# Eight of sixteen input tiles turned by transposing DMAs instead of TensorE

## The chip, the cores and the metric

The kernel runs on all 8 cores of one Trainium2 chip, one sequence of the batch on each core, with no traffic between cores. The metric is the device time of the slowest core in microseconds. Engines by their short names: PE is TensorE's matmul, PEld its weight load, DVE is VectorE, ACT is ScalarE, POOL is GpSimd, SP is SyncE, which here only issues DMAs.

## What is computed

Two decoder layers over x of 2048 tokens by 2048 channels. The change lies in the first step of layer 0, the norm before the mixer and the input projection:

```python
def rms_norm(x, g):
    xf = x.astype(jnp.float32)
    y = xf * lax.rsqrt(jnp.mean(xf * xf, axis=-1, keepdims=True) + EPS)
    return (y * g.astype(jnp.float32)).astype(x.dtype)

h = rms_norm(x, ln_pre_even[i])
p = h @ w_in                                  # (B,S,EVEN_IN)
q, k, v, u, g = jnp.split(p, ...)             # attention, pooling, gate
...                                           # attention and pooling give a, po
y = jnp.concatenate([a, po], axis=-1) * jax.nn.silu(g)
x = x + rms_norm(y @ w_out, ln_post_even[i])
...                                           # layer 1 alike, with convolutions
```

## The kernel before

The sequence is cut into 16 tiles of 128 tokens, taken from the last to the first: the n-th tile handled is rows 15 - n of x. All engines run programs written out by hand, one after another in program order, and wait on semaphores.

The first stage makes R0, the normalised input turned so that channels lie on partitions (128 x 16 blocks x 2048 tokens, bf16), and projects it. For each tile n:

- SP loads x into one of seven buffers xt[n % 7] (`x_load`). From n = 7 on, a load waits until VectorE is done with the tile seven before it (`xn_done`).
- ACT takes the sum of squares and a square root (`square`, L717 and L719).
- DVE takes the reciprocal and multiplies x by it and by the gain row gpre into a bf16 tile xn[n % 2] (`normed`, L933).
- PE turns xn with 16 matmuls against an identity, eight for each of two PSUM banks (`turn_tile`, L442).
- DVE copies both banks into the tile's columns of R0 (`evict_half`, L939).

Between the tiles PE projects (`proj`, L430): the gate weights come in four blocks of 512 columns, each of four column chunks cc, and a projection is 16 matmuls of 128 x 512 that give one chunk for 512 tokens, which is one group of four tiles (tg 3 is tiles n = 0 to 3, tg 0 is n = 12 to 15). In tiles 4 to 7 PE does tg 3 in quarters, as the quarters of the first weight block (`wg0`) arrive; behind each of tiles 8 to 15 stands one whole projection of the first block, four of tg 2 and then four of tg 1; tg 0 follows when all tiles are turned. ACT evicts each projection with a SiLU into R1 (`gate`, L703). ACT handles the gates of tg 3 at its step n = 8 and those of tg 2 at n = 12, ahead of the squares of the tiles that follow. Then come blocks 1 and 2 of the gate weights, 32 projections, and then the attention stage.

POOL issues the weight loads, which cast f32 to bf16: four quarters of block 0 at the start, four of block 1 (`wg1`) as x tiles 11 to 14 arrive or have arrived, and block 2 behind the last projection of block 0.

Two places elsewhere use transposing DMAs already: the attention stage turns 128 x 512 tiles (L1452, 224 times), and the output projection of layer 0 turns the 16 tiles of layer 1's normalised input (L1474), each 128 x 2048, into R1:

```python
Q.dma_start(out=R1[:, :, (15 - n) * 128:(16 - n) * 128], in_=xn1[n % 2][:],
            transpose=True).then_inc(h1_in[n % 2], 16)
```

The functions that the change touches, and what calls them:

Of the kernel before, what the change touches and what calls it, by code (L numbers as in the profile page):

```python
# [86 lines left out]
GS_OF = (0, 1, 2, 0, 1, 2, 0, 1)  # L87
ORDER1 = list(range(8, 16)) + list(range(8))
# [21 lines left out]
def plan_fills():  # L110
# [11 lines left out]
    for n in range(16):  # L122
        f.add(("tr", n, 0), 0)
        f.add(("tr", n, 1), 1)
        if n == 4:
            for cc in range(4):
                f.add(("g", 0, cc, 3), g0_bank(cc, 3))
        if n >= 8:
            cc, tg = n % 4, 4 - n // 4
            f.add(("g", 0, cc, tg), g0_bank(cc, tg))  # L130
# [84 lines left out]
def build():  # L215
# [24 lines left out]
    with ExitStack() as st:  # L240
# [57 lines left out]
        xn = [place("xn", [128, 2048], BF16, 65536 + 4096 * j) for j in range(2)]  # L298
        sqd = place("sqd", [128, 2048], BF16, 73728)
# [82 lines left out]
        sq_done, std_done, rcp_done, xn_done = sem("sq_done"), sem("std_done"), sem("rcp_done"), sem("xn_done")  # L382
        h1_in = sems("h1_in", 2)
# [40 lines left out]
        def tensor_program():  # L424
# [34 lines left out]
            for n in range(16):  # L459
                T.wait_ge(xn_done, n + 1)  # L460
                turn_tile(("tr", n), xn[n % 2])
                if 4 <= n < 8:
                    p = n - 4
                    T.wait_ge(wg0_in[p], 16)
                    if p == 0:
                        wait_turned(("tr", 3))
                    for cc in range(4):
                        proj(("g", 0, cc, 3), wg[0], cc * 128, R0, 3, range(4 * p, 4 * p + 4))
                if n >= 8:
                    cc, tg = n % 4, 4 - n // 4  # L470
                    if cc == 0:
                        wait_turned(("tr", n - 1))
                    proj(("g", 0, cc, tg), wg[0], cc * 128, R0, tg)
            wait_turned(("tr", 15))
# [436 lines left out]
        def vector_program():  # L911
# [8 lines left out]
            def normed(n):  # L920
# [9 lines left out]
                if n >= 2:  # L930
                    b, f, d = FL["tr", n - 2, 1]
                    V.wait_ge(full[b], f)
                V.scalar_tensor_tensor(out=xn[n % 2][:], in0=xt[n % 7][:], scalar=r, in1=gpre[:], op0=MUL,  # L933
# [9 lines left out]
            for n in range(16):  # L943
                if n + 1 < 16 and n != 3:
                    normed(n + 1)
                evict_half(("tr", n), 0, R0, 15 - n)
                evict_half(("tr", n), 1, R0, 15 - n)
# [474 lines left out]
        def sync_program():  # L1422
# [15 lines left out]
            for n in range(9):  # L1438
                Q.wait_ge(xn_done, n + 1)
                x_load(n + 7)  # L1440
# [185 lines left out]
```

## Time and profile before

| | |
|---|---|
| median of 3 runs | 2173.82 us |
| lowest | 2172.74 us |
| profiled execution, span of its slowest core (core 4) | 2171.4 us |
| PE busy | 2114.1 us, 97% |
| DVE busy | 971.4 us, 45% |
| ACT busy | 624.1 us, 29% |
| POOL busy | 609.4 us, 28% |
| DMA engines, first 80 us | full nearly throughout (0.93 to 1.00 in the stretches 0 to 40, 40 to 60, 60 to 80 us) |

The span runs from the first to the last instruction of the slowest core; the time of an execution lies a little above it, here 2.4 us between the span and the median of the runs, and the profiled execution's own time is not given apart from these. The third run took 2584.02 us and is not compared with. Busy shares are averages over very different stages: PE at 97% over the whole says that it is nearly always the engine that sets the pace, and a stage in which it is not has to be looked for in the stretch itself.

### The profile page before, as it was taken

The page shows a single profiled execution, that of the slowest core. Times are in us where ns is not written, and L with a number is a line of the kernel's source. Part 1 is how long each engine was busy: PE and PEld are TensorE (multiplying, and loading weights), DVE is VectorE, ACT ScalarE, POOL GpSimd, SP SyncE. Part 2 cuts the span into 40 slices and gives each one's busy share as a digit, 9 for nine tenths or more (in the row PEclk, how much of TensorE's full clock was granted, in tenths as well). Part 3 has the DMA queues.
Part 4 walks back from the last instruction along what each step waited for, and adds up shares of the span by engine and source line. Part 5 has one row for each costly group of instructions (what it writes and reads, how often), then busy time and mean ns, then how long its engine had stood idle before and what let it go on. Part 6 is the DMA issues. An engine that isn't in the chain of part 4 may idle for free.

```text
span 2171.4 us, 35256 instructions; the slowest of 8 cores (2164.6 to 2171.4 us)
## 1 busy us (share of the span) xinstructions
PE 2114.1 (97%) x12232; PEld 1098.1 (51%) x12460; DVE 971.4 (45%) x1158; ACT 624.1 (29%) x1234; POOL 609.4 (28%) x651
## 2 busy tenths in 40 slices
PE   5999999999999999999999999999999999999998
PEld 3544566666666444444445555544444444444443
DVE  5500177777777687444433232266422222222222
ACT  4511255555554311233322222333000000012221
POOL 0000166666666401233323333400000000003333
PEclk9999999999999999999999999999999999999999
DMA  9442066667676528766661313263422222463444
GB/s 269 124 68 30 16 87 91 94 96 93 87 97 97 86 46 126 175 194 194 194 147 39 78 39 78 54 132 83 81 39 39 39 40 39 78 117 139 152 151 160
DMA packets 203982, 216.61 MB, mean 100 GB/s; under 512 B 162337, under 2 KB 173089, under 8 KB 190241
## 3 DMA queue, kind: packets, MB, share of 16 engines
q1 hardware_dynamic: 180674, 142.52, 27.2%
q0 software_dynamic: 23136, 71.83, 21.2%
q8 instruction: 104, 1.70, 0.3%
q14 instruction: 68, 0.56, 0.1%
HBM read 198.04 MB, written 33.55 MB: 107 GB/s over the span
## 4 chain that ended last, share of the span: by engine, by line
PE 92%; DMA 4%; issue 1%; POOL 1%; DVE 1%; ACT 1%; SPq 0%; POOLq 0%; DVEq 0%; ACTq 0%
PE ps L430 58%; PE ps L694 10%; PE ps L621 9%; PE ps L509 5%; PE ps L640 3%; PE ps L554 2%; PE ps L523 2%; DMA ATt<-At 2%; PE ps L532 1%; PE ps L581 1%; DMA wg<-w0g 1%; PE ps L442 1%; DMA xq<-x 1%; DMA R<-xn 0%; SPq L1452 0%
## 5 line engine op out<-in xcount | busy, mean ns | idle before, releaser
L430 PE MATMUL ps<-R,w1s 128*128 128x512 bf16 x2008 | 440.1, 379 | 2.1
L1271 POOL TENSOR_TENSOR At<-Cr 128x512 bf16<-128x512 f32 (+3 forms) x320 | 289.3, 914 | 272.4 <-DVE Cr L972 234.5
L430 PE MATMUL ps<-R,wg 128*128 128x512 bf16 x1500 | 333.4, 379 | 2.0 <-issue 0.2
L430 PEld LDWEIGHTS ps<-R,w1s 128*128 128x128 bf16 x2048 | 200.4, 98 | 241.6
L430 PE MATMUL ps<-R,wh 128*128 128x512 bf16 x1005 | 250.4, 379 | 1.2
L430 PEld LDWEIGHTS ps<-R,wg 128*128 128x128 bf16 x1536 | 149.5, 98 | 176.3 <-issue 2.1
L430 PE MATMUL ps<-R,w1c 128*128 128x512 bf16 x1000 | 221.8, 379 | 3.3 <-DMA R<-xn 1.9
L972 DVE TENSOR_TENSOR_SCAN Cr<-ps,Cr,msk 128x512 f32<-128x512 f32 (+2 forms) x192 | 207.9, 1083 | 31.5 <-ACT ps L769 10.3
L769 ACT ACTIVATE ps<-ps 128x512 f32<-128x512 f32 (+3 forms) x320 | 164.9, 520 | 152.8 <-PE ps L523 120.7
L972 DVE TENSOR_TENSOR_SCAN Cr<-ps,msk 128x512 f32<-128x512 f32 (+3 forms) x128 | 143.1, 1119 | 107.6 <-ACT ps L769 88.4
L621 PE MATMUL ps<-R,R 128*128 128x512 bf16 x753 | 167.7, 379 | 0.8
L430 PEld LDWEIGHTS ps<-R,w1c 128*128 128x128 bf16 x1024 | 98.7, 98 | 123.5 <-issue 7.2
L430 PEld LDWEIGHTS ps<-R,wh 128*128 128x128 bf16 x1024 | 97.1, 98 | 91.7 <-issue 0.3
L509 PE MATMUL ps<-wh,R 128*128 128x128 bf16 x2048 | 129.3, 219 | 0.8
L1418 POOL TENSOR_TENSOR xr<-xr,tmp 128x512 f32<-128x512 f32 x62 | 76.8, 1271 | 174.9 <-DVE tmp L1211 139.7
L509 PEld LDWEIGHTS ps<-wh,R 128*128 128x128 bf16 x2048 | 120.6, 98 | 6.3
L1332 POOL TENSOR_TENSOR xr<-xr,tmp 128x512 f32<-128x512 f32 x64 | 79.1, 1269 | 150.5 <-DMA xr<-x 105.8
L621 PEld LDWEIGHTS ps<-R,R 128*128 128x128 bf16 x768 | 75.2, 98 | 90.6
L554 PE MATMUL ps<-ATt,Vt 128*128 128x128 bf16 x1088 | 111.7, 219 | 2.2 <-DMA ATt<-At 2.0
L694 PE MATMUL ps<-wo,Ry 128*128 128x512 bf16 x502 | 112.4, 379 | 0.5
L694 PE MATMUL ps<-R,Ry 128*128 128x512 bf16 x501 | 112.4, 379 | 0.6
L430 PE MATMUL ps<-R,wu 128*128 128x512 bf16 x501 | 112.0, 379 | 0.7 <-issue 0.2
(132 smaller groups left out, 1985.7 us busy)
## 6 DMA issues: line engine op xcount, KB each, us to landing
xr<-x SPq DMA_DIRECT2D x16, 1024.0 KB, 8.0
x1s<-xr SPq DMA_DIRECT2D x16, 1024.0 KB, 5.1
w1s<-w1s POOLq DMA_DIRECT2D x8, 2048.0 KB, 14.8
xr<-x1s SPq DMA_DIRECT2D x16, 1024.0 KB, 7.2
out<-xr SPq DMA_DIRECT2D x15, 1024.0 KB, 4.8
wh<-w0h POOLq DMA_DIRECT2D x32, 384.0 KB, 6.1
xt<-x SPq DMA_DIRECT2D x8, 1024.0 KB, 15.3
xq<-x SPq DMA_DIRECT2D x8, 1024.0 KB, 17.6
```

The costliest lines, as they stand in the source:

```text
L430: ins = T.matmul(banks[b], lhsT=w[:, dc, c0:c0 + 128], rhs=src[:, dc, tg * 512:(tg + 1) * 512], start=(dc == 0), stop=(dc == 15))
L509: ins = T.matmul(banks[b][:, part * 128:(part + 1) * 128], lhsT=R0[:, dc, tb * 128:(tb + 1) * 128], rhs=w[:, dc, 256:384], start=(dc == 0) ...
L523: T.matmul(banks[b][:, 0:n], lhsT=qT[P][:, q0:q0 + 128], rhs=kT[P][:, i0:i0 + n], start=True, stop=True).then_inc(full[b], 1)
L554: ins = T.matmul(banks[bv][:, co:co + 128], lhsT=Vt[P][:, b0 + j, :], rhs=at[:, j * 128:(j + 1) * 128], start=(s["first"] and j == 0), sto ...
L621: ins = T.matmul(banks[b], lhsT=y0(fc, i * 128, (i + 1) * 128), rhs=wo0(dg, fc), start=(fc == 0), stop=(fc == 15))
L640: ins = T.matmul(banks[b], lhsT=w[:, du * 128:(du + 1) * 128].bitcast(F32R), rhs=z[:, du:du + 512].bitcast(F32R), start=(du == 0), stop=(d ...
L694: ins = T.matmul(banks[b], lhsT=y1(fi, i * 128, (i + 1) * 128), rhs=wo1(dg, ORDER1[fi]), start=(fi == 0), stop=(fi == 15))
L769: A.activation(out=banks[b][:, 0:n], in_=banks[b][:, 0:n], func=AF.Sigmoid, scale=-QSCALE).then_inc(sig_done, 1)
L972: V.tensor_tensor_scan(out=C[:, 512 * c + 1:512 * c + 1 + n], data0=banks[b][:, 0:n], data1=m[:, 0:n], initial=C[:, 512 * c:512 * c + 1] i ...
L1271: G.tensor_tensor(out=At[t % 5][:, 0:n], in0=C[:, 512 * c:512 * c + n], in1=C[:, 512 * c + 1:512 * c + 1 + n], op=SUB).then_inc(sub_done, 1)
L1332: G.tensor_tensor(out=xr0[n % 2][:, sl], in0=xr0[n % 2][:, sl], in1=tmp0[dg % 2][:], op=ADD).then_inc(add_done, 1)
L1418: G.tensor_tensor(out=xr1[n % 3][:, sl], in0=xr1[n % 3][:, sl], in1=tmp1[dg % 2][:], op=ADD).then_inc(padd_done, 1)
```

## The change

Tiles 8 to 15 are no longer turned by PE. SP issues one transposing DMA for each, straight from the normalised tile into R0, as soon as DVE has written the tile. The 16 identity matmuls and the two evictions of each of these tiles go, and two semaphores (`h0_in`) take their place: one counts the landings of tiles 8 to 11, the other those of 12 to 15, 64 each. PE waits for the first ahead of tg 1 and for the second ahead of tg 0. There are six buffers for normalised tiles in place of two; the four new ones (xe) lie in the part of R1 that the gates of block 1 fill later. Tiles 8 and 9 use the two old buffers, 10 to 13 the new ones, 14 and 15 the old ones again, and DVE therefore waits for the landing of tiles 8 to 11 ahead of writing tile 14.

```diff
+XN_OF = (0, 1) * 5 + (2, 3, 4, 5, 0, 1)
...
     for n in range(16):
-        f.add(("tr", n, 0), 0)
-        f.add(("tr", n, 1), 1)
+        if n < 8:
+            f.add(("tr", n, 0), 0)
+            f.add(("tr", n, 1), 1)
...
+        xn += [nc.alloc_sbuf_tensor_at("xe%d" % j, [128, 2048], BF16, offset=R1o + 16384 + 4096 * j) for j in range(4)]
...
+        h0_in = sems("h0_in", 2)
...
             for n in range(16):
-                T.wait_ge(xn_done, n + 1)
-                turn_tile(("tr", n), xn[n % 2])
+                if n < 8:
+                    T.wait_ge(xn_done, n + 1)
+                    turn_tile(("tr", n), xn[n % 2])
...
                 if n >= 8:
                     cc, tg = n % 4, 4 - n // 4
-                    if cc == 0:
-                        wait_turned(("tr", n - 1))
+                    if n == 8:
+                        wait_turned(("tr", 7))
+                    if n == 12:
+                        T.wait_ge(h0_in[0], 64)
                     proj(("g", 0, cc, tg), wg[0], cc * 128, R0, tg)
-            wait_turned(("tr", 15))
+            T.wait_ge(h0_in[1], 64)
...
-                if n >= 2:
+                if 2 <= n < 10:
                     b, f, d = FL["tr", n - 2, 1]
                     V.wait_ge(full[b], f)
-                V.scalar_tensor_tensor(out=xn[n % 2][:], in0=xt[n % 7][:], scalar=r, in1=gpre[:], op0=MUL,
+                if n >= 14:
+                    V.wait_ge(h0_in[0], 64)
+                V.scalar_tensor_tensor(out=xn[XN_OF[n]][:], in0=xt[n % 7][:], scalar=r, in1=gpre[:], op0=MUL,
                                        op1=MUL).then_inc(xn_done, 1)
...
-                evict_half(("tr", n), 0, R0, 15 - n)
-                evict_half(("tr", n), 1, R0, 15 - n)
+                if n < 8:
+                    evict_half(("tr", n), 0, R0, 15 - n)
+                    evict_half(("tr", n), 1, R0, 15 - n)
...
-            for n in range(9):
+            for n in range(16):
                 Q.wait_ge(xn_done, n + 1)
-                x_load(n + 7)
+                if n < 9:
+                    x_load(n + 7)
+                if n >= 8:
+                    Q.dma_start(out=R0[:, :, (15 - n) * 128:(16 - n) * 128], in_=xn[XN_OF[n]][:],
+                                transpose=True).then_inc(h0_in[n // 12], 16)
```

On PE, at tile 8 of the first stage, this stood before (xn is the normalised tile, R the turned input, wg the weights; drained_N is the count of bank N's evictions):

```order
L442 MATMUL ps<-identb,xn_64 128x128 [waits xn_done,drained_0]
L442 MATMUL ps<-identb,xn_64 128x128 x7
L442 MATMUL ps<-identb,xn_64 128x128 [waits drained_1]
L442 MATMUL ps<-identb,xn_64 128x128 x7
L430 MATMUL ps<-R_47,wg_54 128x512 [waits drained_0,drained_1,drained_6]
L430 MATMUL ps<-R_47,wg_54 128x512 x15
```

And this stands there now, up to the first projection of the third group:

```order
L434 MATMUL ps<-R_47,wg_54 128x512 [waits drained_0,drained_1,drained_6]
L434 MATMUL ps<-R_47,wg_54 128x512 x15
L434 MATMUL ps<-R_47,wg_54 128x512 [waits drained_7]
L434 MATMUL ps<-R_47,wg_54 128x512 x15
L434 MATMUL ps<-R_47,wg_54 128x512 [waits drained_2]
L434 MATMUL ps<-R_47,wg_54 128x512 x15
L434 MATMUL ps<-R_47,wg_54 128x512 [waits drained_3]
L434 MATMUL ps<-R_47,wg_54 128x512 x15
L434 MATMUL ps<-R_47,wg_54 128x512 [waits h0_in_0,drained_4]
L434 MATMUL ps<-R_47,wg_54 128x512 x15
```

The four projections of tg 2 now follow each other directly, and the fifth waits for DMAs (h0_in_0) where each waited for turned tiles.

On SP, at the end of the x loads of the first stage, this stood before (xt and xq are the x buffers, mst the attention mask; the last row belongs to attention):

```order
L1424 DMA xq_62<-x 128x2048 [waits xn_done]
L1424 DMA xt_56<-x 128x2048 [waits xn_done]
L1424 DMA xt_57<-x 128x2048 [waits xn_done]
L1424 DMA mst_91<-cst 128x128 [waits sq_done]
L1452 DMA_TRANSPOSE ATt_82<-At_77 128x4x128 [waits sub_done]
```

And now:

```order
L1434 DMA xt_57<-x 128x2048 [waits xn_done]
L1453 DMA_TRANSPOSE R_47<-xn_64 128x16x128
L1453 DMA_TRANSPOSE R_47<-xn_65 128x16x128 [waits xn_done]
L1453 DMA_TRANSPOSE R_47<-xe_66 128x16x128 [waits xn_done]
L1453 DMA_TRANSPOSE R_47<-xe_67 128x16x128 [waits xn_done]
L1453 DMA_TRANSPOSE R_47<-xe_68 128x16x128 [waits xn_done]
L1453 DMA_TRANSPOSE R_47<-xe_69 128x16x128 [waits xn_done]
L1453 DMA_TRANSPOSE R_47<-xn_64 128x16x128 [waits xn_done]
L1453 DMA_TRANSPOSE R_47<-xn_65 128x16x128 [waits xn_done]
L1434 DMA mst_95<-cst 128x128 [waits sq_done]
```

All eight transposes stand behind the last load of x on SP's queue and ahead of the load of the attention mask. The line numbers of the profile below are those of the kernel before.

## Rows read from the trace of the kernel before

**Rows 1.** The page's first line: the span of the slowest core.
```profile
span 2171.4 us, 35256 instructions; the slowest of 8 cores (2164.6 to 2171.4 us)
```

**Rows 2.** Chain of work that ended last, shares of the span by engine.
```profile
PE 92%; DMA 4%; issue 1%; POOL 1%; DVE 1%; ACT 1%; SPq 0%; POOLq 0%; DVEq 0%; ACTq 0%
```

**Rows 3.** Busy us by stretch: PE, PEld, DVE, ACT, POOL; granted clock, DMA share, GB/s.
```profile
56.00:60.00 4.00, 3.95 (x31) 2.32 (x31) 3.83 (x5) 3.99 (x7) 0.53 (x1) 1.00 1.01 348
...
80.00:84.00 4.00, 4.00 (x29) 2.10 (x27) 3.83 (x5) 3.53 (x6) 0.00 (x0) 1.00 0.13 27
...
92.00:96.00 4.00, 3.95 (x20) 1.78 (x19) 0.00 (x0) 0.79 (x2) 0.00 (x0) 1.00 0.00 0
```

**Rows 4.** Timeline from tile 8 on: start, us, engine, line, operation, count.
```profile
57.32 1.06 PE L442 MATMUL ps<-identb,xn 128*128 128x128 bf16 x16
...
58.43 3.40 PE L430 MATMUL ps<-R,wg 128*128 128x512 bf16 x15
...
61.67 1.06 PE L442 MATMUL ps<-identb,xn 128*128 128x128 bf16 x16
...
88.64 21.53 PE L430 MATMUL ps<-R,wg 128*128 128x512 bf16 x97
...
95.81 0.60 ACT L703 ACTIVATE R<-ps 128x512 bf16<-128x512 f32 x1 [2.86 <-PE ps L430]
99.26 0.60 ACT L703 ACTIVATE R<-ps 128x512 bf16<-128x512 f32 x1 [2.85 <-PE ps L430]
```

**Rows 5.** The same timeline, DVE: the multiply of tile 11 and two evictions.
```profile
66.11 2.35 DVE L933 SCALAR_TENSOR_TENSOR xn<-xq,stat,gpre 128x2048 bf16<-128x2048 f32 x1 [0.17 <-DVE stat L924]
...
68.38 1.28 DVE L939 COPY R<-ps 128x1024 bf16<-128x1024 bf16 x2
```

**Rows 6.** The load of tile 15: issue on SP (ns; start us), and landing.
```profile
L1424 SPq DMA_DIRECT2D xt<-x x1: 328/328/328, 55.3 to 55.3; - x1
...
DMA to landing us min/median/max: 22.2/22.2/22.2
```

**Rows 7.** SP's issues around one transpose of layer 1's input.
```profile
939.03 0.33 SPq L1424 DMA_DIRECT2D xr<-x  x1
943.81 3.00 SPq L1474 DMA_TRANSPOSE R<-xn  x1
```

**Rows 8.** Landing of the load issued at 939.03 us.
```profile
DMA to landing us min/median/max: 7.6/7.6/7.6
```

**Rows 9.** Landing of the transpose issued at 943.81 us.
```profile
DMA to landing us min/median/max: 4.7/4.7/4.7
```

**Rows 10.** The stretch behind the landing of tile 15; columns as in rows 3.
```profile
77.50:82.00 4.50, 4.50 (x34) 2.55 (x33) 2.61 (x3) 4.35 (x6) 0.00 (x0) 1.00 0.48 91
```

**Rows 11.** All 16 transposes of that kind: issue in ns (min/median/max), and landing.
```profile
L1474 SPq DMA_TRANSPOSE R<-xn x16: 2962/3139/6893, 902.5 to 1108.7; - x16
...
DMA to landing us min/median/max: 4.5/5.1/9.0
```

**Rows 12.** Two stretches of the attention stage with transposes on SP's queue.
```profile
449.00:450.00 1.00, 1.00 (x8) 0.51 (x7) 1.00 (x2) 0.00 (x0) 0.65 (x2) 1.00 0.68 131
451.00:452.00 1.00, 1.00 (x10) 0.56 (x8) 0.90 (x2) 0.66 (x2) 0.54 (x2) 1.00 0.63 124
```

**Rows 13.** ACT: the last gate eviction of tg 2 and the square behind it.
```profile
74.97 0.60 ACT L703 ACTIVATE R<-ps 128x512 bf16<-128x512 f32 x1 [3.35 <-PE ps L430]
75.46 1.90 ACT L717 ACTIVATE sqd<-xt 128x2048 bf16<-128x2048 f32 x1
```

**Rows 14.** PE at tile 4, after an idle time (in brackets, with what ended it).
```profile
38.33 1.86 PE L442 MATMUL ps<-identb,xn 128*128 128x128 bf16 x16 [7.43 <-DVE xn L933]
40.42 3.95 PE L430 MATMUL ps<-R,wg 128*128 128x512 bf16 x15 [0.22 <-issue]
```

**Rows 15.** The stretch of 40 to 42 us; columns as in rows 3.
```profile
40.00:42.00 2.00, 1.78 (x7) 0.78 (x7) 1.13 (x2) 1.00 (x2) 0.00 (x0) 1.00 0.98 342
```

**Rows 16.** POOL's load of weight block 2, and what it waited for.
```profile
106.61 0.53 POOL L1229 DMA_DIRECT2D wg<-w0g  x1 [40.13 <-PE ps L430]
```

## The prediction

> **What bounds the kernel now.** I first read the spans of all cores: the slowest, whose execution is profiled, took 2171.4 us, the fastest 2164.6 [rows 1], so one core can be followed. The chain of work that ended last is TensorE for 92% of the span and DMA for 4% [rows 2]: whatever shifts TensorE's first stage shifts the end. Then I cut the first 100 us into stretches of 4 us [rows 3]. From about 40 us on TensorE has no gap, while the 16 DMA engines are full (1.01 at 56 us) and fall to 0.13 only at 80 us. The reader is to see two resources there, TensorE busy at every moment and the DMA engines with no room until the normalised tiles are nearly all made. The engine timeline shows what TensorE does there [rows 4]: for each tile from 8 to 15, 16 identity matmuls and then one projection of 16 matmuls, and the next tile's transposes begin 4.35 us after these (57.32 to 61.67 us). Projections alone come 3.45 us apart, as the ScalarE evictions behind them show (95.81 and 99.26 us). So a turned tile costs TensorE 0.9 us net (the 1.06 us of the row overlaps the projection behind it).
>
> **What the change takes away.** Eight tiles by 0.9 us are 7.1 us of TensorE, all on the path. With the tile times of [rows 4] the projections of the columns of tiles 4 to 7 (I call each four of them a column group) now run from 57.3 us to 57.3 + 4 x 3.45 = 71.1 us with nothing between. VectorE loses two evictions a tile, 1.28 us together, and keeps the normalising multiply of 2.35 us [rows 5]; that is 10 us off an engine that bounds nothing once TensorE no longer waits for it. It brings the tiles earlier by little, since they wait for x to arrive. I cost this at nothing.
>
> **What it adds, and where that stands.** The third column group may not begin before tiles 8 to 11 have landed, the fourth not before 12 to 15. What was a wait of TensorE on VectorE becomes a wait on the SP queue. That queue is the one that loads x, and the change puts the first transpose right behind the load of tile 15. That load is issued at 55.3 us and lands 22.2 us later, at 77.5 us [rows 6], on engines that are full all that time. So the decisive question is when a transpose that is issued at 56 to 70 us is done. Three numbers give it.
>
> First, order. In the last stage of layer 0 the same kind of transpose is issued 4.8 us behind a load of x on the same queue [rows 7]. The load lands 7.6 us after its issue, at 946.6 us [rows 8], and the transpose 4.7 us after its own, at 948.5 us [rows 9]: behind the load and close on it. I take it that a transpose waits for the loads ahead of it. Then nothing of tiles 8 to 11 moves before about 77.5 us.
>
> Second, what other work is left at that moment. The casting loads of the second weight block (POOL's queue) still run: from 77.5 to 82 us the engines are busy 0.48 of the time, which is 2.2 us of full engines [rows 10].
>
> Third, the price of a transpose. Sixteen of this shape took 4.5 to 9.0 us from issue to landing, median 5.1, with the issue itself some 3.1 us on SP [rows 11], but these overlap. What they hold the engines for shows in the attention stage, where transposes of 128x512 (a quarter of one of ours) move their 128 KB in about a microsecond: 131 KB at a share of 0.68, 124 KB at 0.63 [rows 12]. That is about 195 GB/s of full engines, so 512 KB hold them 2.7 us. Bounds: 1.5 us at the best rate that x loads show (348 GB/s in the stretch at 56 us [rows 3]), 5.1 us if the transposes do not overlap at all. I take 2.7 because it is measured on the same operation.
>
> The Trainium skill, page "Advanced Engine Details and Errata", section "X-Bar Transpose (TRN2)", says that transposing DMAs are as fast as regular ones, 350 to 400 GB/s. By that a tile would take an estimated 1.3 to 1.5 us and the wait below would be some 5 us shorter and the time some 2183 us. The 195 GB/s of [rows 12] speak against it.
>
> So tiles 8 to 11 have landed at 77.5 + 2.2 + 4 x 2.7 + 0.5 = 91.0 us; the 0.5 is an estimate for the landing itself, within the 1.9 us between the two landings in [rows 8, 9], most of which is transfer. TensorE, free at 71.1 us, waits 19.9 us.
>
> **After the wait.** Eight projections remain, 27.6 us. The fourth group's tiles should be covered. VectorE may not write tiles 14 and 15 before tiles 8 to 11 have landed, because it reuses their buffers. That puts tile 14 at 91.0 + 2.35 = 93.4 us and tile 15 at 96.1 us; behind VectorE's wait stands nothing but the attention mask. Four more transposes by 2.7 us end at about 102.3 us. The third group's projections run until about 106 us, so 4 us of cover are left; at 5.1 us a transpose the cover is gone and some 5 us are added. The squares of tiles 14 and 15 stand behind the gate evictions of the second group on ScalarE [rows 13], which come earlier than before; with 1.90 us each they end long before 91 us.
>
> A long wait also slows what follows it. After 7.4 us without work the 16 identity matmuls took 1.86 us in place of 1.06 and the first 15 matmuls of 512 columns recorded behind them 3.95 us [rows 14], against 3.40 us for as many in a warm stretch [rows 4]. The granted clock reads 1.00 (2.4 GHz) in that stretch [rows 15], so I price it by the durations: 0.8 + 0.55 = 1.4 us. A wait of 19.9 us is longer, but the pace can only fall to that once; bounds are 0 and about 3 us.
>
> **The sum.** Before, the first block of projections ends at 88.64 + 5 x 3.45 = 105.9 us [rows 4]. After: 91.0 + 27.6 + 1.4 = 120.0 us. The difference is 14.1 us. Nothing later takes it back: the next loads on POOL wait for this block's last projection [rows 16], so they move along, and TensorE then has four long stretches of weights that are already there. The span of 2171.4 us becomes 2185.5; the median of the runs shown is 2.4 us above the span, so the time is 2173.8 + 14.1 = **2187.9 us**, 0.65% more. A measurement of this kernel tells about 2%, some 43 us, from no change.
>
> **Rivals.**
> *Interleaved.* The transposes do not queue behind the loads but share the engines with them from 56 us on. For it: nothing in [rows 7 to 9] shows a strict order engine by engine. Then the third group starts in time or a few us late, but the engines' total work is the same. The load of tile 15 lands at about 77.5 + 10.8 = 88.3 us, and after it come its square (1.90), root and reciprocal (some 0.9), multiply (2.35) and its own transpose (5.1), 98.6 us. The fourth group, before at 92.1 us, starts 6.5 us late; with the slow restart that is about 2181 us.
>
> *Faster: free transposes.* If moving data inside the chip's own memory costs the loads nothing and overtakes them, tile 11's transpose, issued when its multiply ends at 68.5 us [rows 5], has landed 5.1 us later, at 73.6 us. Tile 15 is still loaded at 77.5 us, multiplied at 82.7 and turned at 87.8, just when the third group ends, and the block ends at 101.6 us, 4.3 us early: 2169.5 us. It decides if the third group starts before about 78.3 us (105.9 - 27.6). Against it: the share of 1.01 while x is loaded [rows 3].
>
> *Serial issue.* SP stands in each issue until the engines take the descriptors; the longest landing of [rows 11] is 9.0 us and its issue took 6.9. If all eight cost 6.9 us one after another behind 77.5 us, the third group starts at about 105 us and the fourth at 133: a block end at 147, 41 us late, 2215 us. Against it: the median issue takes 3.1 us [rows 11], and the casting loads that could slow them are over at 82 us.
>
> *No effect.* The transposes land in time, but TensorE is then held by something that this trace hides, so that the block ends where it did: 2173.8 us. The identity matmuls are gone from the order of instructions, so this takes two errors that cancel.
>
> The Trainium skill, page "DMA: Bandwidth & Descriptors", section "Queues, rings and completion order", says that each DMA engine consumes the descriptors of one ring in order and takes turns between rings packet by packet. By that rule the transposes stand behind the x loads and beside the casting loads, as in the forecast, and the interleaved rival loses weight; [rows 7 to 9] agree with it, but do not prove it.
>
> **How the numbers follow.** Forecast (queued behind the loads; with transposes between 1.5 and 5.1 us the third group starts between 86 and 101 us, so +9 to +24 us) 0.70; interleaved 0.13; free 0.06; serial issue 0.08; no effect 0.03. The range leaves out the faster end, the serial case and the slow tail of the forecast: 2178 to 2198. Only a serial case worse than priced passes 43 us, so slower by over 2% gets 0.03, faster 0.01, within 2% 0.96.
>
> **What would show it.** In the profile after: no identity matmuls behind tile 7; the second group without gaps from 57.3 to 71.1 us; TensorE idle until about 91 us, released by a DMA into R; the load of tile 15 still landing near 77.5 us and the first transpose soon after it; DMA share near 1 until about 90 us; the first matmuls after the wait at half pace; no second wait before the fourth group; the blocks behind it as long as before, only shifted. The forecast is wrong if the transposes land before the load of tile 15, if they take more than 5 us each, or if the loads of x themselves land later.

## The result and the profile after

The changed kernel takes 2190.0 us (median of 4 runs, the lowest 2188.1). Its ratio to the kernel before is 1.0074, 95% interval 1.0060 to 1.0088: about 16 us slower, 0.7%, against a forecast of 14.1 us and 2187.9 us. In some runs, of every kernel here, two or more cores ran at a lower granted clock and took longer, mostly by 20 us or more; where that hit many runs of a kernel I say that its time is unclear and read the spans of the other cores.

The slowest core of the profiled execution is now core 5. The page of after, its first line and the shares of the chain that ended last:

```profile
span 2187.0 us, 35181 instructions; the slowest of 8 cores (2178.8 to 2187.0 us)
...
PE 83%; DMA 8%; POOL 3%; SPq 2%; issue 1%; DVE 1%; ACT 1%; POOLq 0%; DVEq 0%; ACTq 0%
```

Against [rows 1, 2] the span has grown by 15.6 us. TensorE's share of the chain has fallen from 92 to 83%, but the first stage has little part in that: SP's transposes are 1.4% of the chain. On this core the chain now also runs through loads of x (5.6%) and POOL's additions (3.2%) in the output projection of layer 0, where TensorE has 0.6% (10.2% on this core before); on cores 0, 4, 6 and 7 TensorE still has 93 or 94%. The timeline of after on core 5 (start, us, engine, line, operation, count; in brackets the idle time and what ended it):

```profile
53.73 16.57 PE L434 MATMUL ps<-R,wg 128*128 128x512 bf16 x76
...
54.22 28.13 SPq L1453 DMA_TRANSPOSE R<-xn  x2
...
82.44 9.43 SPq L1453 DMA_TRANSPOSE R<-xe  x4
...
89.52 2.35 DVE L942 SCALAR_TENSOR_TENSOR xn<-xt,stat,gpre 128x2048 bf16<-128x2048 f32 x1 [14.61 <-DMA R<-xe]
...
89.68 35.62 PE L434 MATMUL ps<-R,wg 128*128 128x512 bf16 x152 [19.38 <-DMA R<-xe]
90.06 0.15 PEld L434 LDWEIGHTS ps<-R,wg 128*128 128x128 bf16 x1 [0.27 <-issue]
90.48 0.15 PEld L434 LDWEIGHTS ps<-R,wg 128*128 128x128 bf16 x1 [0.28 <-issue]
...
91.96 5.00 SPq L1453 DMA_TRANSPOSE R<-xn  x2
...
120.66 0.53 POOL L1239 DMA_DIRECT2D wg<-w0g  x1 [56.27 <-PE ps L434]
```

The reader is to see one long wait. TensorE runs out of work at 70.3 us, stands for 19.38 us until a DMA into R lands, and then works without a second wait: at the fourth group, some 16 us later, tiles 12 to 15 are there. POOL's next weight load, which stands behind the last projection of the block, is issued at 120.66 us; on this core it was 106.22 us before (the same row as [rows 16]). Over the eight cores that point moves from 106.94 to 120.46 us, by 13.5 us in the mean. The waits are 18.1 to 19.4 us on all cores.

When the transposes moved, the issues and landings on core 5 tell: first the load of tile 15, then all eight transposes (issue in ns, min/median/max, first and last start).

```profile
L1434 SPq DMA_DIRECT2D xt<-x x1: 327/327/327, 53.8 to 53.8; - x1
...
DMA to landing us min/median/max: 21.5/21.5/21.5
```

```profile
L1453 SPq DMA_TRANSPOSE R<-xn x4: 2399/3293/23953, 54.2 to 94.6; - x4
L1453 SPq DMA_TRANSPOSE R<-xe x4: 2135/2278/2467, 82.4 to 89.6; - x4
...
DMA to landing us min/median/max: 4.5/4.9/28.4
```

Tile 15 is there at 53.8 + 21.5 = 75.3 us. The transpose of tile 8, issued at 54.2 us, holds SP for 23.95 us and lands at 82.6 us, 28.4 us after its issue and 7.3 us behind the load. Tile 9's follows at 78.3 us and is issued in 4.08 us; those of tiles 10 to 13 are issued in 9.43 us, 2.36 us each; 512 KB in that time are 222 GB/s. Now the stretches around the wait (busy us of PE, PEld, DVE, ACT, POOL; granted clock; DMA share; GB/s):

```profile
72.00:76.00 4.00, 0.00 (x0) 0.00 (x0) 0.16 (x1) 3.08 (x5) 0.00 (x0) 0.83 1.23 146
76.00:80.00 4.00, 0.00 (x0) 0.00 (x0) 0.00 (x0) 1.78 (x3) 0.00 (x0) 0.50 1.08 184
...
84.00:88.00 4.00, 0.00 (x0) 0.00 (x0) 0.00 (x0) 0.00 (x0) 0.00 (x0) 0.50 1.15 215
...
92.00:96.00 4.00, 4.00 (x12) 1.46 (x11) 2.73 (x2) 0.00 (x0) 0.00 (x0) 0.61 1.14 209
96.00:100.00 4.00, 4.00 (x20) 1.86 (x19) 0.00 (x0) 2.38 (x3) 0.00 (x0) 1.00 0.86 162
```

Where before the engines fell to a share of 0.13 at 80 us [rows 3], they are now full until 96 us. The granted clock reads 0.83 in the first stretch of the wait and 0.50 (1.2 GHz) in the later ones, still 0.61 in the one after TensorE has resumed, and then 1.00: the weight loads of the timeline are 0.42 us apart (90.06, 90.48) and 12 matmuls fit into a stretch that holds 20 later.

The shift is passed on. The first transpose of attention on core 5 starts at 277.7 us (263.3 before), the last at 758.5 (745.3 before):

```profile
L1466 SPq DMA_TRANSPOSE ATt<-At x224: 1172/1175/3383, 277.7 to 758.5; - x112
```

### The profile page after: what moved, and what is told of

Same layout as the page of the kernel before. It is cut to its first block, busy times and chain, and to the rows that moved or that the text cites. A ratio compares the mean times of both kernels' runs of the same rounds, so it can differ in the third digit from the quotient of the medians.

```text
span 2187.0 us, 35181 instructions; the slowest of 8 cores (2178.8 to 2187.0 us)
## 1 busy us (share of the span) xinstructions
PE 2125.6 (97%) x12332; PEld 1092.3 (50%) x12332; DVE 960.3 (44%) x1142; ACT 623.0 (28%) x1234; POOL 609.8 (28%) x651
## 2 busy tenths in 40 slices
DMA packets 220621, 220.79 MB, mean 101 GB/s; under 512 B 178977, under 2 KB 189729, under 8 KB 206881
## 3 DMA queue, kind: packets, MB, share of 16 engines
q0 software_dynamic: 23136, 71.83, 20.8%
## 4 chain that ended last, share of the span: by engine, by line
PE 83%; DMA 8%; POOL 3%; SPq 2%; issue 1%; DVE 1%; ACT 1%; POOLq 0%; DVEq 0%; ACTq 0%
PE ps L434 58%; PE ps L701 10%; DMA xr<-x 6%; PE ps L516 5%; POOL xr L1342 3%; PE ps L647 3%; PE ps L561 3%; PE ps L530 3%; SPq L1453 1%; DMA xt<-x 1%; DMA wg<-w0g 1%; PE ps L628 1%; PE ps L588 1%; PE ps L539 1%; DMA R<-xn 0%
## 5 line engine op out<-in xcount | busy, mean ns | idle before, releaser
L1281 POOL TENSOR_TENSOR At<-Cr 128x512 bf16<-128x512 f32 (+3 forms) x320 | 289.3, 912 | 269.5 <-DVE Cr L982 255.5
L434 PE MATMUL ps<-R,wg 128*128 128x512 bf16 x1536 | 339.0, 382 | 19.4 <-DMA R<-xe 19.4
L434 PE MATMUL ps<-R,w1c 128*128 128x512 bf16 x1024 | 226.3, 381 | 2.7 <-DMA R<-xn 2.7
L982 DVE TENSOR_TENSOR_SCAN Cr<-ps,Cr,msk 128x512 f32<-128x512 f32 (+2 forms) x192 | 207.9, 1083 | 29.9 <-ACT ps L776 10.4
L982 DVE TENSOR_TENSOR_SCAN Cr<-ps,msk 128x512 f32<-128x512 f32 (+3 forms) x128 | 143.2, 1119 | 106.1 <-ACT ps L776 88.8
L1428 POOL TENSOR_TENSOR xr<-xr,tmp 128x512 f32<-128x512 f32 x62 | 76.7, 1268 | 175.0 <-DVE tmp L1221 122.6
L516 PEld LDWEIGHTS ps<-wh,R 128*128 128x128 bf16 x2048 | 120.6, 98 | 6.3
## 6 DMA issues: line engine op xcount, KB each, us to landing
xt<-x SPq DMA_DIRECT2D x8, 1024.0 KB, 14.3
```

The costliest lines, as they stand in the source:

```text
L434: ins = T.matmul(banks[b], lhsT=w[:, dc, c0:c0 + 128], rhs=src[:, dc, tg * 512:(tg + 1) * 512], start=(dc == 0), stop=(dc == 15))
L516: ins = T.matmul(banks[b][:, part * 128:(part + 1) * 128], lhsT=R0[:, dc, tb * 128:(tb + 1) * 128], rhs=w[:, dc, 256:384], start=(dc == 0) ...
L982: V.tensor_tensor_scan(out=C[:, 512 * c + 1:512 * c + 1 + n], data0=banks[b][:, 0:n], data1=m[:, 0:n], initial=C[:, 512 * c:512 * c + 1] i ...
L1281: G.tensor_tensor(out=At[t % 5][:, 0:n], in0=C[:, 512 * c:512 * c + n], in1=C[:, 512 * c + 1:512 * c + 1 + n], op=SUB).then_inc(sub_done, 1)
L1428: G.tensor_tensor(out=xr1[n % 3][:, sl], in0=xr1[n % 3][:, sl], in1=tmp1[dg % 2][:], op=ADD).then_inc(padd_done, 1)
```

## The experiments

My theory after the result was that of the prediction: the transposes stand in SP's queue behind the loads of x, then cost about 2.4 us each, and TensorE comes back at half pace. Rivals: the DMA engines, busy with other queues' loads, make them wait, and not the queue; the price of a transpose, not its place, does it; and the price is that of transposing itself.

**The half clock.** Eighty idle matmuls, whose results nobody uses, are to keep TensorE busy through the wait.

```diff
                     if n == 12:
+                        for k in range(80):
+                            T.matmul(banks[0], lhsT=wg[0][:, k % 16, 0:128], rhs=R0[:, k % 16, 1536:2048], start=True,
+                                     stop=True)
                         T.wait_ge(h0_in[0], 64)
```

> TensorE gets 80 extra matmuls of 128x512 into a free PSUM bank (results unused) between the second column group and its wait for tiles 8 to 11: 80 x 0.216 = 17.3 us inside a wait of 18 to 19.4 us. Theory (behind the wait the clock is granted at half, 1.2 GHz, until about 95 us, so that 12 or 13 matmuls take 0.427 in place of 0.216 us): granted clock 1.00 behind the wait, 2.6 us gained, 2187.4 us. Rival (the loss is the wait alone, the slow restart is hidden by something later, such as the tiles 12 to 15): 2190 us. A wait that itself moves would show transposes hindered by matmuls.

On core 5, the end of the wait and of the block (timeline), and one stretch (columns as above):

```profile
90.26 34.91 PE L434 MATMUL ps<-R,wg 128*128 128x512 bf16 x161 [2.07 <-DMA R<-xe]
...
118.59 0.53 POOL L1242 DMA_DIRECT2D wg<-w0g  x1 [54.13 <-PE ps L434]
```

```profile
92.00:96.00 4.00, 4.00 (x20) 1.85 (x19) 3.27 (x4) 1.88 (x2) 0.00 (x0) 1.00 1.14 211
```

The clock is 1.00 and 20 matmuls fit into the stretch. From the end of the wait to POOL's load the block takes 28.3 us in place of 31.0 on core 5 (118.59 - 90.26 against 120.66 - 89.68). It takes 28.3 us on six cores, against 29.6 to 31.0 us on the eight cores of after, so the restart costs 1.3 to 2.7 us. On cores 2 and 4 the wait outlasted the idle matmuls by 4.0 and 3.8 us, and the clock read 0.50 and 0.57 in the stretch of 92 to 96 us. The transposes of tiles 10 to 13 now take 9.6 to 11.2 us of SP (10.2 in the mean of the cores) instead of 9.4 to 9.9 (9.7), the wait ends about 1 us later in the mean, and the ratio is 1.0072 (1.0027 to 1.0116): no difference from after that this interval can tell. The clock's part is shown in the trace and not in the time.

**Place or price.** Tiles 8 to 11 are turned by TensorE as before, only 12 to 15 by DMA.

```diff
-        if n < 8:
+        if n < 12:
             f.add(("tr", n, 0), 0)
...
                     if n == 12:
-                        T.wait_ge(h0_in[0], 64)
+                        wait_turned(("tr", 11))
...
-                if n >= 8:
+                if n >= 12:
                     Q.dma_start(out=R0[:, :, (15 - n) * 128:(16 - n) * 128], in_=xn[XN_OF[n]][:],
                                 transpose=True).then_inc(h0_in[n // 12], 16)
...
```

> Only tiles 12 to 15 are turned by DMA, into the four extra buffers; tiles 8 to 11 go back to identity matmuls and evictions. Theory (the cost is one wait, set by the queue behind the last x load, not a price by tile): four transposes have landed at about 90.8 us where x tile 15 lands at 77.5, and TensorE, 3.5 us faster over tiles 12 to 15, wants them at 88.6 us: a wait of about 2 us, a net gain of 1 to 1.5 us on the kernel before, 2172.5 us. Rival (each tile that a DMA turns costs 2 us): half of the 16 us stays, 2182 us.

Core 4, the timeline at the fourth group:

```profile
89.36 20.88 PE L434 MATMUL ps<-R,wg 128*128 128x512 bf16 x94 [1.42 <-DMA R<-xe]
...
103.88 0.53 POOL L1237 DMA_DIRECT2D wg<-w0g  x1 [40.49 <-PE ps L434]
```

The waits are 0.5 to 2.3 us, the block ends at 104.8 us in the mean, 2.2 us earlier than before, and the ratio is 0.9978 (0.9950 to 1.0006). Four transposes that are needed late cost nothing that this interval can tell, where a fixed price for each tile would have left half of the 16 us. It is the place.

**What each costs.** The first four transposes are issued twice; the waits for them count 128 in place of 64.

```diff
...
+                if n == 12:
+                    Q.wait_ge(h0_in[0], 128)
+                if 8 <= n < 12:
+                    Q.dma_start(out=R0[:, :, (11 - n) * 128:(12 - n) * 128], in_=xn[XN_OF[n]][:],
+                                transpose=True).then_inc(h0_in[0], 16)
...
```

> Each of the transposes of tiles 8 to 11 is issued twice; the extra one goes into columns of the turned input that a later transpose overwrites, and the waits for these four tiles count eight landings; the transposes of tiles 12 to 15 start behind them. Theory (behind the last x load a transpose takes 2.4 us of a full queue, and the wait is as long as this queue): four more are 9.6 us, 2199.6 us, no second wait of more than 2 us before the fourth group. Rival (the transposes mostly wait for the loads and overlap, so their number hardly matters): 3 us or less, below 2193 us.

```profile
99.50 30.78 PE L434 MATMUL ps<-R,wg 128*128 128x512 bf16 x129 [29.26 <-DMA R<-xe]
...
130.61 0.53 POOL L1239 DMA_DIRECT2D wg<-w0g  x1 [65.98 <-PE ps L434]
```

This timeline of core 5 has the wait at 29.26 us and the block's end 10 us behind that of after (10.3 in the mean of the cores): 2.5 us for each additional transpose. The ratio is 1.0102 (1.0068 to 1.0136).

**Transposing or small pieces.** The same DMAs move the same bytes in pieces of 256 bytes, without transposing.

```diff
-                    Q.dma_start(out=R0[:, :, (15 - n) * 128:(16 - n) * 128], in_=xn[XN_OF[n]][:],
-                                transpose=True).then_inc(h0_in[n // 12], 16)
+                    Q.dma_start(out=R0[:, :, (15 - n) * 128:(16 - n) * 128], in_=xn[XN_OF[n]][:].rearrange("p (a b) -> p a b", a=16)
+                                ).then_inc(h0_in[n // 12], 16)
```

> The eight DMAs copy the normalised tiles into the same columns without transposing, in pieces of 256 bytes, so the projections of these columns take data that is not turned; queue, waits and bytes are the same. Theory (a part of the price is the transposing itself: 195 to 220 GB/s against 350 for x loads): the copies take 1.5 us each behind the x loads, the wait ends 3 to 4 us earlier, about 2186 us. Rival (pieces of 256 bytes cost the same turned or not): 2190 us.

Core 0, timeline:

```profile
54.49 24.85 SPq L1453 DMA_DIRECT2D R<-xn  x2
...
79.43 10.58 SPq L1453 DMA_DIRECT2D R<-xe  x4
...
89.95 10.34 PE L434 MATMUL ps<-R,wg 128*128 128x512 bf16 x36 [19.37 <-DMA R<-xe]
```

The wait (17.8 to 19.4 us on the cores) and the 10.58 us for four are near those of the transposes (18.1 to 19.4; 9.4 to 9.9). The pieces are the same, too: the pages count 162337 packets of under 512 bytes before, 178977 in after and 178849 here. So the price is not that of transposing. Whether the small pieces set it, or the way from the chip's own memory into itself, no run separates. The time is unclear (ratio 1.0145, 1.0059 to 1.0231); cores 0 to 5 took 2182.3 to 2190.4 us. The Trainium skill, "Advanced Engine Details and Errata", section "X-Bar Transpose (TRN2)", calls transposing DMAs as fast as regular ones: this run agrees, for regular ones in such pieces. Its 350 to 400 GB/s are not seen; 222 GB/s were measured, and the measurement decides.

**Queue or engines.** ScalarE issues the transposes of tiles 8 to 11 on its own queue, where nothing stands ahead of them; SP's transposes wait until they are done.

```diff
+                if 8 <= n < 12:
+                    A.wait_ge(xn_done, n + 1)
+                    A.dma_start(out=R0[:, :, (15 - n) * 128:(16 - n) * 128], in_=xn[XN_OF[n]][:],
+                                transpose=True).then_inc(h0_in[0], 16)
...
-                if n >= 8:
+                if n == 12:
+                    Q.wait_ge(h0_in[0], 64)
+                if n >= 12:
```

> The transposes of tiles 8 to 11 are issued by ScalarE on its own queue, each behind the square of the tile after it; those of 12 to 15 stay on SP and wait for the first four to land. Theory (a transpose waits for the x loads because it stands behind them in the same queue): the first transpose lands well ahead of x tile 15, within 10 us of its issue at about 58 us, TensorE's first wait ends at 75 to 82 us, x tile 15 lands some 8 us later than 75 us, and a second wait ahead of the fourth group appears: 2178 to 2184 us. Rival (the engines are simply full, so it does not matter on which queue a transpose stands): the first wait ends at 88 us or later, 2190 us or more.

Core 0: the first two issues on ScalarE (timeline), the landing of the first, then the load of tile 15 and its landing.

```profile
57.64 1.82 ACTq L741 DMA_TRANSPOSE R<-xn  x1
...
61.80 20.80 ACTq L741 DMA_TRANSPOSE R<-xn  x1
```

```profile
DMA to landing us min/median/max: 25.2/25.2/25.2
```

```profile
L1438 SPq DMA_DIRECT2D xt<-x x1: 327/327/327, 54.1 to 54.1; - x1
...
DMA to landing us min/median/max: 22.6/22.6/22.6
```

With an empty queue of its own, tile 8's transpose lands 25.2 us after its issue, at 82.8 us, behind the load of tile 15 (76.7 us) as in after. So the order in the queue, which was my theory, is not the whole cause. What happens in between stands in the DMA records, by queue: packets, MB, share of the 16 engines. First core 0 of this run from 62 to 72 us, where q0 has POOL's casting loads, q1 the x loads on SP and q10 ScalarE's transposes; then core 5 of after from 76 to 80 us, where q1 has SP's transposes.

```profile
q0 software_dynamic: 224, 0.85, 51.7%
q1 hardware_dynamic: 216, 1.60, 46.7%
q10 hardware_dynamic: 217, 0.06, 2.7%
```

```profile
q0 software_dynamic: 187, 0.65, 87.9%
q1 hardware_dynamic: 348, 0.09, 19.6%
```

The reader is to see counts that are nearly equal, and bytes that are not. In the first stretch the three queues move 224, 216 and 217 packets, but a packet is some 3.8 KB in a casting load, 7.4 KB in an x load and 0.26 KB in a transpose. So the transposes move 0.06 MB in 10 us, and in after 0.09 MB in 4 us beside the casting loads alone. The order in the queue counts as well: on core 5 of after the trace has the first packet of a transpose at 71.5 us (70.5 to 72.0 on the cores), as the x loads ahead of it run out (their last large packet starts at 73.9 us), and here at 62.0 us.

TensorE's wait is even longer, 21.3 to 23.0 us: ScalarE stands 20.8 us in its second issue, and those of tiles 10 and 11 follow only at 84.9 and 89.1 us. The spans of cores 0 to 3 are 2184.1 to 2188.5 us, and the time is unclear (1.0105, 1.0047 to 1.0163). The Trainium skill, "DMA: Bandwidth & Descriptors", "Rules for kernel authors", says that spreading DMAs over issuing engines gains no bandwidth, as all run on the same 16 engines; the 25.2 us agree. The Trainium skill, "DMA: Bandwidth & Descriptors", "Queues, rings and completion order", has each DMA engine take turns between queues, packet by packet; the counts of 224, 216 and 217 agree.

**Which load is in the way.** The casting loads of weight block 1 wait until the first, or until all, transposes have landed.

```diff
-                G.wait_ge(x_in_s[n % 7], 32)
+                G.wait_ge(h0_in[0], 64)
```

> GpSimd's four loads of weight block 1 wait for tiles 8 to 11 to be turned in place of x tiles 11 to 14, so the x loads and the first transposes have the DMA engines to themselves. Theory (transposes stand behind the x loads on SP's queue, and these share full engines with the casting loads): x tile 15 lands at about 70.5 us in place of 75 to 77.5, the first transpose needs no more than 5 us behind it, TensorE's wait ends at about 81 to 82 us in place of 90.5 and the time is 2181 to 2182 us; block 1 of the weights then lands at about 105 us, ahead of its need at 112. Rival (the transposes are held up by SP's issue or by their own pace, whatever else runs): the wait ends where it did, 2190 us.

```diff
-                G.wait_ge(x_in_s[n % 7], 32)
+                G.wait_ge(h0_in[1], 64)
```

> The loads of weight block 1 wait until tiles 12 to 15 are turned too. Theory (transposes beside casting loads are slow: with the loads released at 78 us one transpose stood 15.6 us in its issue; alone they take 2.4 us each): first wait ends at 78 us as in the run with the loads released there, no second wait before the fourth group, block 0 ends at about 107 us, the weights land from 96 to 108 us and TensorE takes the quarters as they come: 2174 to 2177 us, level with the kernel before or a little above it. Rival (the second wait of that run came from the transposes' own queue or from VectorE's wait for buffers): it stays, 2185 us.

Timeline of core 1 with the loads behind the first four, then the issues on core 5:

```profile
77.94 16.48 PE L434 MATMUL ps<-R,wg 128*128 128x512 bf16 x64 [6.76 <-DMA R<-xe]
...
101.19 29.09 PE L434 MATMUL ps<-R,wg 128*128 128x512 bf16 x121 [6.77 <-DMA R<-xn]
```

```profile
L1453 SPq DMA_TRANSPOSE R<-xe x4: 2306/2572/15628, 71.0 to 78.7; - x4
```

And core 1 with the loads behind all eight:

```profile
78.90 51.37 PE L434 MATMUL ps<-R,wg 128*128 128x512 bf16 x226 [6.74 <-DMA R<-xe]
```

Without casting loads beside them the x loads land earlier (tile 15 at 68.2 us on core 1) and tile 8's transpose 1.9 us behind that, not 7.3 as on core 5 of after (1.8 to 1.9 and 7.0 to 8.2 on the cores). The first wait shrinks to 5.6 to 8.0 us. In the first form the casting loads then meet the transposes of tiles 13 to 15 and do the same to them: an issue of 15.6 us and a second wait of 6.4 to 8.8 us, and the time is unclear (1.0096, 1.0051 to 1.0142), its four lowest runs took 2184.3 to 2186.6 us. In the second form there is one wait; on cores 0 to 5 it is 6.3 to 7.5 us, and the block ends at 108.3 to 110.2 us. These cores took 2170.5 to 2177.8 us, the time is unclear (1.0066, 1.0010 to 1.0122). So the casting loads, on POOL's queue, hold back the transposes on SP's.

**The x loads alone.** Both edits together: ScalarE's queue, and no casting loads.

> As the run with the transposes of tiles 8 to 11 on ScalarE's queue, and the casting loads of weight block 1 wait until tiles 12 to 15 are turned: only x loads (SP's queue) compete with the first transposes (ScalarE's). In the run before, the first transpose landed 25 us after its issue although nothing stood ahead of it in its queue. Theory A (a transpose in a queue of its own still gets next to nothing while another queue keeps the engines full, whichever it is): it lands when the last x load does, 68 to 71 us, 10 to 13 us after its issue. Theory B (the casting loads of GpSimd's queue starve it, the x loads do not): it lands within 6 to 7 us, at about 65 us, ahead of x tile 15.

Core 0, in the same order as above:

```profile
58.70 1.73 ACTq L741 DMA_TRANSPOSE R<-xn  x1
```

```profile
DMA to landing us min/median/max: 12.0/12.0/12.0
```

```profile
L1438 SPq DMA_DIRECT2D xt<-x x1: 328/328/328, 54.9 to 54.9; - x1
...
DMA to landing us min/median/max: 14.1/14.1/14.1
```

The transpose lands at 70.7 us, tile 15 at 69.0 us: again close behind the last x load, with nothing ahead of it in its queue. From 60 to 68 us its queue moved 553 packets with 0.14 MB, that of the x loads 345 with 2.46 MB. TensorE's first wait is 9.2 to 10.4 us on the cores. The ratio is 1.0030 (1.0017 to 1.0044).

**The loads held back.** Tiles 14 and 15 are loaded behind the transpose of tile 11, the casting loads last.

```diff
-                G.wait_ge(x_in_s[n % 7], 32)
+                G.wait_ge(h0_in[1], 64)
...
-                if n < 9:
+                if n < 7:
                     x_load(n + 7)
...
+                if n == 11:
+                    x_load(14)
+                    x_load(15)
```

> The x loads of tiles 14 and 15 are issued behind the transpose of tile 11 in place of ahead of that of tile 8, and the casting loads wait until tiles 12 to 15 are turned. Theory (the transposes get the engines when the loads issued before them are through, so fewer loads ahead bring them forward): x tile 13 lands at about 62 us, tiles 8 to 11 have landed at 73 to 74 us, TensorE's first wait falls from 19 to 2 or 3 us without half clock, a second wait of 1 to 3 us for tile 15, block 0 ends at about 102 us: 4 us less than the kernel before, ratio 0.998. Rival (the wait is set by the total of the transfers, in whatever order): the second wait takes what the first gives, block 0 ends at 107 us or later, ratio 1.000 or more.

```profile
72.08 13.97 PE L434 MATMUL ps<-R,wg 128*128 128x512 bf16 x64 [0.88 <-DMA R<-xe]
...
79.66 1.91 ACT L724 ACTIVATE sqd<-xt 128x2048 bf16<-128x2048 f32 x1 [0.39 <-DMA xt<-x]
...
82.48 2.35 DVE L942 SCALAR_TENSOR_TENSOR xn<-xt,stat,gpre 128x2048 bf16<-128x2048 f32 x1 [0.17 <-DVE stat L931]
...
89.85 40.48 PE L434 MATMUL ps<-R,wg 128*128 128x512 bf16 x179 [3.79 <-DMA R<-xn]
```

On core 2 (timeline) the first wait is all but gone, 0.88 us, and 3.79 us come ahead of the fourth group. What ends that wait is tile 15, which is now loaded late: its square starts at 79.66 us, its multiply ends at 84.8 us, and its transpose, issued at 85.1 us, lands 4.6 us later. The block ends at 106.1 to 109.5 us on cores 2, 3, 6 and 7, where 102 was hoped for. The time is unclear (1.0075, 1.0032 to 1.0117), its four lowest runs took 2172.7 to 2176.3 us: the wait moved, and nothing sure was won.

**Other work in the wait.** Block 1's projections of tiles 0 to 7 are put ahead of block 0's third and fourth group; `h0_in` counts tiles 8 to 13 and 14, 15. A control has the same order with all tiles turned by TensorE.

```diff
...
+            for tg in (1, 0):
+                T.wait_ge(h0_in[1 - tg], (32, 96)[tg])
+                for cc in range(4):
+                    proj(("g", 0, cc, tg), wg[0], cc * 128, R0, tg)
...
```

> All eight tiles stay with the DMAs; TensorE does the eight projections of weight block 1 for the first two column groups (tiles 0 to 7) between the second group of block 0 and the groups that need tiles 8 to 15: 27.6 us of work where it waited 18 to 19 us. One landing count holds tiles 8 to 13, the other 14 and 15; ScalarE waits for the first ahead of block 1's gates, which overwrite the extra buffers. Theory (the loss is only the wait for the queue, and the 7.1 us of identity matmuls are truly saved once something covers it): no wait of TensorE on a transposing DMA, no half clock, and 7 us less than the kernel before: a ratio of 0.9968, some 2166 us. Rival (the transposes also cost elsewhere, by slowing the loads of weight block 1, or the 7 us were never on the path): 2173 us or more, with TensorE waiting for weights.

> The same kernel as the run with the new order and all eight DMAs, again, beside the control on the same chip. Theory: 7 us less than the kernel before and than the control, ratio 0.997 (2166 to 2167 us); the interval of the run before, 0.990 to 0.998, was wide. Rival: level with the control.

> A control without transposing DMAs: the kernel before with block 1's projections of tiles 0 to 7 done ahead of block 0's projections of tiles 8 to 15, all tiles turned by TensorE. Theory (in the run with this order and the DMAs the gain is the identity matmuls that left TensorE): nothing gained, ratio 1.000, TensorE busy without a gap. Rival (the new order itself is what gains, by relaxing waits): ratio 0.996 to 0.997 as in that run.

Core 2 of the second run of the new order: timeline, and two stretches.

```profile
54.38 85.97 PE L429 MATMUL ps<-R,wg 128*128 128x512 bf16 x396
```

```profile
70.00:80.00 10.00, 10.00 (x47) 4.35 (x46) 2.77 (x4) 8.38 (x12) 0.00 (x0) 1.00 1.20 141
80.00:90.00 10.00, 10.00 (x48) 4.57 (x47) 0.00 (x0) 0.00 (x0) 0.00 (x0) 1.00 1.17 214
```

TensorE has no wait while the DMA engines are as full as in after (1.20, 1.17), and the clock stays at 1.00. The first run gave a ratio of 0.9941 (0.9901 to 0.9981); the second, beside the control, 0.9967 (0.9952 to 0.9981), about 7.2 us faster than before. The control gave 0.9996 (0.9986 to 1.0006): the order by itself is worth nothing that this interval can tell. This version beats both kernels, and its gain agrees with the price of the identity matmuls that the prediction named, 7.1 us.

## Why the prediction was right, and where not

The time came out as forecast, +16 us against +14.1, by the mechanism named: a wait of TensorE ahead of the third group. Step by step:

*Saved.* Eight tiles by 0.9 us: held. The new order without a wait is 7.2 us faster (4 to 10 us by its interval), its control is not. The second group ends at 70.3 us on core 5 and 72.2 on core 4, against 71.1.

*"First, order. [...] I take it that a transpose waits for the loads ahead of it."* Held, but it is half of the reason. On core 5 of after no packet of a transpose moves before 71.5 us, and the load of tile 15 lands no later than forecast (76.2 us on core 4). But a transpose on an empty queue lands only after 25.2 us (12.0 without casting loads): loads on other queues hold it back too, packet against packet. The load and transpose of [rows 7 to 9] could not show that, since they shared a queue. Either reason takes away the premise of the interleaved rival, a share of the engines from 56 us on.

*Casting loads left.* This is the step that missed. The forecast gave the transposes the engine time that the casting loads leave, and so counted 2.2 us [rows 10]. What the runs show in its place: beside casting loads a transpose gets a packet of 256 bytes for some 4 KB of theirs, so it hardly moves until they are done. On core 5 of after their last packet starts at 80.3 us, 5.0 us behind the landing of tile 15; until then 644 of the 8192 packets of tiles 8 to 11 had moved. With 2.2 + 2.7 + 0.5 us the first transpose would have landed 5.4 us behind tile 15; it took 7.3 us, and 1.9 us where the casting loads were moved away. They cost some 5 us, not 2.2.

*Price.* 2.7 us was taken; 2.36 (after) and 2.5 (issued twice) were measured, so 195 GB/s was somewhat low and the bounds of 1.5 and 5.1 far off. On core 4, which the forecast followed, the misses offset: tile 15 lands at 76.2 us and not 77.5 (1.3 us early), the first transpose 7.6 us behind it and not 5.4 (2.2 us late), and three more take 6.9 us and not 8.1 (1.2 us early). So the third group starts there at 90.7 us, forecast 91.0 (89.7 on core 5); the wait is 18.5 us (19.4 on core 5), forecast 19.9. Part of the accuracy is luck.

*Fourth group covered.* Held. VectorE's multiply of tile 14 waited 14.6 us and ran at 89.5 us, the last transpose, issued at 94.6 us, landed 4.9 to 5.2 us later, before 100 us, and the group begins some 6 us after that. Nobody waits.

*Restart.* 1.4 us was taken from [rows 14]; 1.3 to 2.7 were measured, within the bounds. The row came from a wait of 7.4 us, behind which the clock read 1.00 [rows 15]; here it read 0.50 first.

*The sum.* On core 5, 89.7 + 27.6 + 2.6 + 0.7 (POOL's issue lag, 106.6 against 105.9 before) = 120.6 us; measured 120.66. The step "Nothing later takes it back" held: +14.4 us at the first attention transpose, +13.2 at the last.

*Rivals.* The serial one would have needed eight slow issues behind the loads; tile 9's took 4.1 us there and those of tiles 10 to 13 2.1 to 2.5 us. Free transposes are excluded by the 19.4 us, no effect by the interval of the ratio.

Open: the spans grew by 14.3 us in the mean of the cores (2168.5 to 2182.9), the medians by 16. The traces show where the slowest cores lost more: from layer 0's last pooling matmul (L588 of after) to layer 1's first convolution matmul (L647), which takes in the output projection of layer 0, core 5 takes 260.2 us (256.2 before) and core 3 259.9 us (255.7 before), the others 256.0 to 257.2 us (255.5 to 257.6 before). Stretches of 258 to 261 us there stand on single cores of other kernels too, in the new order and with four DMAs among them. What makes them was not tried. So some 13.5 us of the 16 came by the forecast's way, and the rest by none of its terms.

## What to carry to other kernels

Moving transposes from a busy engine to DMA cost nothing here where they were needed late, and paid (7 us) where the waiting engine had other work until they landed. Look at the DMA share of the stretch between the making of the data and its use, and at the packets: ask which other queues are at work there and how large their packets are, and don't count on the engine time that they seem to leave. Changing the issuing engine did not make room. Delaying the loads that were in the way moved the wait to whoever needed them.

## What the runs showed of the hardware

- Three queues with work shared the DMA engines by packets and not by bytes: 224, 216 and 217 packets, 0.85, 1.60 and 0.06 MB in 10 us. A transpose of 128x2048, in packets of 256 bytes, took 25.2 us to landing beside x and casting loads, 12.0 us beside x loads, 4.5 to 4.9 us (least and median on core 5 of after) otherwise. A copy in the same pieces that did not transpose was held back alike: 24.85 us of SP for the first two.
- Behind loads on the same queue no packet of a transpose moved until these ran out, 71.5 us on core 5 of after for an issue at 54.2 us.
- The engine that issues them can stand in an issue while they are held back: 23.95 us on SP in the first, 20.8 us on ScalarE in the second (1.82 us in its first), against 2.1 to 2.5 us.
- The granted clock read 0.50 from 76 us on, with TensorE without work since 70.3 us, and 0.61 in the stretch of 92 to 96 us, TensorE having resumed at 89.7; behind a wait of 7.4 us it had read 1.00 [rows 14, 15], and behind waits of 4.0 and 3.8 us in the run with idle matmuls it read 0.50 and 0.57.
